# Both halves of the first expert pass's gate and up weights loaded ahead of the ring, and the second pass's products moved directly behind the first's

## Chip, cores, metric

One core of one Trainium2 chip runs the whole program. The metric is the device time of one execution in microseconds, the median over several runs.

## What is computed

An encoder trunk of two layers (DEPTH 2) on 256 tokens of 1024 channels, float32. Each layer has a mixer part (short gated convolution beside latent attention, gates, an output projection) and a mixture-of-experts part. Only the second part is touched:

```python
scores = sigmoid(h @ w_router); choose a group, then 2 of its 4 experts (16 experts)
a = silu(h @ w_e_gate[e]) * (h @ w_e_up[e])      # 1024 -> 256, each expert
routed = sum over the chosen e of combine[e] * (a @ w_e_down[e])   # 256 -> 1024
x = x + gate * (routed + shared_expert(h))
```

All 16 experts' weights are read in each layer: gate and up are 1024 x 256 and down is 256 x 1024 for each expert.

## The kernel before

**Passes.** The 16 experts of a layer are worked off in seven passes of 2, 2, 4, 2, 1, 1 and 4 experts (`PASS_EXPERTS`, L84). A pass has 128 token slots, shared by its experts. The tokens of the slots are gathered by products with a one-hot matrix into `hE` (L246), in three groups of passes, `GATHER = ((0, 2), (2, 5), (5, 7))`: group 0 serves passes 0 and 1. ScalarE and VectorE scale and shift each gathered block out of PSUM into `hE` (`modulate_gathered`, L942 and L1449). For pass i, `gate_up(i)` (L2082) multiplies the gathered tokens by the pass's gate and up weights into PSUM bank 4 + i % 2, the activation is formed on ScalarE and VectorE, `turn_act(i)` (L2111) turns it, `down(i)` (L2119) multiplies by the down weights, and `add_tokens(i)` (L2139) scatters the result to the tokens.

**TensorE's order in a layer's expert part** is written out by hand (L2153 to L2174): gate_up(0); the gather of group 1 (`gather_rest(1)`, L2043); `turn_weighted` (L2067), which turns the seven passes' combine weights, two passes at a time, into the PSUM banks of `TURN_BANKS = (5, 6, 7, 6)`; gate_up(1); the gather of group 2; turn_act(0); down(0); gate_up(2); turn_act(1); the shared expert's down products; add_tokens(0); down(1); and so on. ScalarE reads the turned weights with an accumulated sum (`read_turned`, L954, the instruction at L959) and counts `weights_read`; VectorE makes masks of them (L1562).

**Weights.** All large weights go through a ring of five slots of 2 MiB each (`ring`, `RING = 5`). The list `chunks` (L433 on) fixes their order, and the SyncE queue issues them in that order (loop at L600). Before it issues chunk n it waits until chunk n - 5 has been used:

```python
if n >= RING:
    sp.wait_ge(*chunks[n - RING][1])
load(ring[:, n % RING, :], pieces, slot_loaded[n % RING])
```

A pass's gate and up weights are one 2 MiB chunk for each of its experts ("gu", l, i, part), each cut by rows so that a chunk holds a part of the rows of all its experts. Its down weights follow one pass later ("down", l, i, half): one chunk of 2 MiB for a pass of two experts, 1 MiB for one, two of 2 MiB for four. From the shared expert on, the order is: shared; gu 0.1; gu 1.0, gu 1.1; down 0; gu 2.0 to 2.3; down 1; gu 3.0, 3.1; down 2.0, 2.1; gu 4.0; down 3; gu 5.0; down 4; gu 6.0 to 6.3; down 5; down 6.0, 6.1; then the next layer's input projection. A gate and up chunk is free when its products are done (`gu_psum`), a down chunk when down's products are done (`down_psum`). Passes 2 to 6 name their experts by load, so at gu 2.0 the queue first waits for `order_ready` (L605).

The first half of pass 0, gu 0.0, doesn't use the ring: it is loaded to `early` (L279), a piece of the scratch tile `work`, at a fixed place during attention (`EARLY_BEFORE`, L524; L617). In layer 0 the ada weights of the next layer (four chunks "ada", 3, 0 to 3) come after the attention's output projection `wo` and ahead of the shared expert; TensorE uses them at L1658.

The names `merged_ready` (the mixer's gated sum, L1316), `x_squared` (L228, scratch of the norm's squares) and `x_masked` (L259, the high bits of the normed tokens) matter only for where the new space lies.

Of the kernel before, what the change touches and what calls it, by code (L numbers as in the profile page):

```python
# [28 lines left out]
ACT = mybir.ActivationFunctionType  # L29
# [6 lines left out]
P = 128  # L36
# [22 lines left out]
def trunk(nc, x, c, positions, w_ada, b_ada, g_mix, g_ffn, w_in, conv_w, g_q_a, w_uq, g_kv_a, w_ukv,  # L59
# [49 lines left out]
    TURN_BANKS = (5, 6, 7, 6)  # L109
# [9 lines left out]
    with ExitStack() as ctx:  # L119
# [108 lines left out]
        x_squared = part(10760, T, D)  # L228
# [17 lines left out]
        hE = part(9224, C, COLS)  # L246
# [12 lines left out]
        x_masked = part(9224 + C // 2 * COLS, T, D)  # L259
# [19 lines left out]
        early = part(5128, CHUNK)  # L279
# [5 lines left out]
        early_loaded = signal("early_weights_loaded", 16 * 4)  # L285
# [238 lines left out]
        EARLY_BEFORE = lambda l: ("ada", 3 * l + 2, 3)  # L524

# [20 lines left out]
        def col(name, l, i, n=1):  # L546
            return cols[:, PRM[name, l] + i:PRM[name, l] + i + n]

# [10 lines left out]
        def _(sp):  # L559
# [40 lines left out]
            for n, (pieces, _) in enumerate(chunks):  # L600
# [100 lines left out]
        def _(act):  # L701
# [38 lines left out]
            def square_x(l, which):  # L740

                if not which and not l:
                    act.wait_ge(x_loaded.sem, 16)
                for t in range(T):
                    if which:
                        act.wait_ge(*mix_added(l, t + 1))
                    elif l:
                        act.wait_ge(*moe_added(l - 1, t + 1))
                    ins = nc.scalar.activation(x_squared[:, t, :], x_sb[:, t, :], ACT.Square, accum_out=sumsq[:, t, 0:1])
                ins.then_inc(x_squares.sem, 1)  # L750
# [55 lines left out]
            for l in range(L):  # L806
# [135 lines left out]
                def modulate_gathered(n, bank):  # L942

                    g, q = divmod(n, C)
                    at = cols_of(g)
                    act.wait_ge(*gather_psum(l, n + 1))
                    nc.scalar.activation(hE[:, q, at], psum[:, bank, 0:at.stop - at.start], ACT.Identity,
                                         bias=sh_of(l, 1)[:, q:q + 1],
                                         scale=gain[:, l % 2, 1, q:q + 1]).then_inc(hE_act.sem, 1)
# [42 lines left out]
                with act.If(listed > 0):  # L992
                    with act.Fori(0, ITERS) as j:
                        with act.If(listed > 2 * j):
                            act.wait_ge(x_gathered.sem, j + before + 1)
                            for q in range(0, C, 2):
                                ins = nc.scalar.activation(hE[:, q, 0:P],
# [18 lines left out]
        def _(ve):  # L1016
# [157 lines left out]
            for l in range(L):  # L1174
# [274 lines left out]
                def modulate_gathered(n, bank):  # L1449
# [4 lines left out]
                    nc.vector.tensor_scalar(hE[:, q, at], psum[:, bank, 0:at.stop - at.start], gain[:, l % 2, 1, q:q + 1],  # L1454
# [88 lines left out]
                for i in range(STEPS + 1):  # L1543
# [10 lines left out]
                    if i < 2:  # L1554
                        for n in range((i + 1) * C + 1, (i + 2) * C, 2):
                            modulate_gathered(n, n % 4)
                    if i == 0:
                        for b in range(4):
# [4 lines left out]
                                                    0.0, None, ALU.is_gt).then_inc(combT_ready.sem, 1)  # L1563
                    if i >= 1:
# [26 lines left out]
                with ve.If(listed > 0):  # L1591
                    with ve.Fori(0, ITERS) as j:
                        with ve.If(listed > 2 * j):
# [12 lines left out]
                            for q in range(1, C, 2):  # L1606
                                ins = nc.vector.tensor_scalar(hE[:, q, 0:P],
# [38 lines left out]
        def _(pe):  # L1646
# [165 lines left out]
            for l in range(L):  # L1812
# [269 lines left out]
                def gate_up(i):  # L2082

                    if i == 1:
                        pe.wait_ge(*weights_read(l, 1))
                    elif i >= 2:
                        pe.wait_ge(*act_ready(l, i - 1))
# [5 lines left out]
                    for part_no in range(n):  # L2093
                        if i == 0 and part_no == 0:
                            pe.wait_ge(*early_loaded(l, 16 * 4))
                            w = early
# [4 lines left out]
                        for m in range(C // n):  # L2101
# [3 lines left out]
                            for k in range(n):  # L2105
                                ins = nc.tensor.matmul(psum[k * width:(k + 1) * width, 4 + i % 2, :],  # L2106
                                                       hE[:, q, i * P + k * width:i * P + (k + 1) * width],
# [45 lines left out]
                for i in range(STEPS + 2):  # L2153
                    if i < STEPS:
                        gate_up(i)
                    if i == 0:
                        gather_rest(1)
                        turn_weighted()
                    elif i == 1:
# [17 lines left out]
                with pe.If(listed > 0):  # L2177
                    with pe.Fori(0, ITERS) as j:
                        with pe.If(listed > 2 * j):
# [17 lines left out]
                            for q in range(C):  # L2197
                                for k in range(2):
                                    w = ring[:, (first + k) % RING, :].rearrange("p (c n) -> p c n", c=C)
                                    ins = nc.tensor.matmul(psum[k * SLOTS:(k + 1) * SLOTS, 7, :],  # L2200
                                                           hE[:, q, k * SLOTS:(k + 1) * SLOTS],
# [51 lines left out]
```

## Time and profile before

| | |
|---|---|
| runs | 765.37, 765.63, 766.23 us; median 765.63 |
| profiled execution | 764.53 us |
| its span, first to last instruction | 762.6 us |
| TensorE's mean granted clock | 0.975 |
| TensorE busy | 691.6 us, 91% of the span |
| DMA | 213.80 MB, mean 280 GB/s over the span |

The rows below come from the profiled execution. Times are microseconds from the span's start. PE is TensorE's products, PEld its weight loads, DVE VectorE, ACT ScalarE, SPq the queue of SyncE, which issues the weights' transfers. A number like L2106 is a line of the kernel. The span is 1.93 us shorter than the profiled execution's own time, and that execution is 1.10 us below the median.

### The profile page before, as it was taken

The numbers are of one execution on the slowest core, as the hardware profiler recorded it, in microseconds if no ns is written. First come the engines' busy times: TensorE is split into PE (matmuls) and PEld (weight loads), VectorE is DVE, ScalarE is ACT, GpSimd is POOL, SyncE is SP. The second block draws the span as 40 slices with busy tenths as digits, with TensorE's granted clock in tenths as the row PEclk, the third lists the DMA queues.
The fourth block names the chain that finished last, engine by engine and source line by source line (L and its number), as shares of the span: only waits on it lengthen the run. The fifth ranks groups of instructions, "written<-read, shape, count | busy, mean of one in ns | idle before, by whom it ended". The sixth has DMA issues, their size and how long they took to land.

```text
span 762.6 us, 8785 instructions
## 1 busy us (share of the span) xinstructions
PE 691.6 (91%) x3278; PEld 452.8 (59%) x3278; DVE 346.2 (45%) x699; ACT 147.8 (19%) x339; POOL 29.9 (4%) x31
## 2 busy tenths in 40 slices
PE   1999997999999999969759999999999799996975
PEld 0668786888744854424236878788874385442422
DVE  2203254765634853274152035476654385326325
ACT  1202232223002232101021122122300223200111
POOL 1000030010000000000000001100200000000000
PEclk9999999999999999999989999999999999998989
DMA  8999241688996989999999243368889706999993
GB/s 268 374 340 398 101 183 42 257 338 289 363 406 220 349 292 353 365 370 356 374 385 366 71 159 111 111 227 334 322 329 344 263 15 207 332 363 373 357 370 136
DMA packets 125453, 213.80 MB, mean 280 GB/s; under 512 B 7178, under 2 KB 86112, under 8 KB 120288
## 3 DMA queue, kind: packets, MB, share of 16 engines
q1 hardware_dynamic: 122272, 211.57, 78.6%
q10 hardware_dynamic: 3136, 1.63, 1.0%
q8 instruction: 28, 0.46, 0.2%
q14 instruction: 17, 0.14, 0.1%
HBM read 212.13 MB, written 1.05 MB: 280 GB/s over the span
## 4 chain that ended last, share of the span: by engine, by line
PE 64%; SPq 16%; DVE 8%; DMA 4%; issue 3%; ACT 2%; POOL 2%; DVEq 0%; POOLq 0%; ACTq 0%
PE psum L1704 22%; SPq L597 15%; PE psum L1961 7%; PE psum L2106 5%; PE psum L1648 4%; PE psum L1780 4%; PE psum L1990 4%; PE psum L2021 4%; PE psum L2134 2%; DMA ring<-in_w_e_up 2%; PE psum L1925 2%; DMA ring<-in_w_ada 2%; POOL rstd L671 2%; PE psum L1821 1%; PE psum L2147 1%
## 5 line engine op out<-in xcount | busy, mean ns | idle before, releaser
L1704 PE MATMUL psum<-hT,ring 128*128 128x256 f32 x768 | 170.4, 380 | 0.0
L1704 PEld LDWEIGHTS psum<-hT,ring 128*128 128x128 f32 x768 | 146.2, 191 | 20.8 <-issue 0.8
L2106 PE MATMUL psum<-ring,work 128*32 128x512 f32 (+2 forms) x480 | 100.1, 628 | 17.5 <-DMA ring<-in_w_e_up 17.5
L2106 PEld LDWEIGHTS psum<-ring,work 128*32 128x32 f32 (+2 forms) x480 | 32.4, 134 | 81.1 <-issue 67.7
L1268 DVE SCALAR_TENSOR_TENSOR work<-ring,c_act,work 128x2048 f32<-128x2048 f32 x28 | 66.3, 2368 | 0.5
L1648 PE MATMUL psum<-ident,work 128*128 128x128 f32 (+2 forms) x262 | 42.4, 300 | 22.9 <-DVE work L1094 10.1
L1648 PEld LDWEIGHTS psum<-ident,work 128*128 128x128 f32 (+2 forms) x262 | 32.7, 151 | 44.0 <-issue 23.6
L1704 PE MATMUL psum<-work,ring 128*128 128x256 f32 x256 | 56.2, 380 | 1.9 <-DVE work L1257 1.1
L2134 PE MATMUL psum<-ring,work 128*32 128x512 f32 (+2 forms) x256 | 51.3, 597 | 5.4 <-DMA ring<-in_w_e_down 4.3
L1961 PE MATMUL psum<-ring,work 128*128 128x512 f32 x128 | 56.1, 594 | 0.0
L1704 PEld LDWEIGHTS psum<-work,ring 128*128 128x128 f32 x256 | 48.4, 190 | 10.1 <-DVE work L1257 2.0
L1574 DVE SCALAR_TENSOR_TENSOR w_lat<-psum,slot_weight,gate_rows 128x512 f32<-128x512 f32 x28 | 21.0, 749 | 57.5 <-PE psum L2134 57.5
L1961 PEld LDWEIGHTS psum<-ring,work 128*128 128x128 f32 x128 | 24.0, 190 | 29.5 <-issue 29.4
L1550 DVE SCALAR_TENSOR_TENSOR work<-work,psum 128x256 f32<-128x256 f32 x14 | 5.9, 421 | 72.0 <-ACT work L976 72.0
L971 ACT ACTIVATE y_high<-w_lat 128x512 fp32r<-128x512 f32 x28 | 17.7, 631 | 97.1 <-DVE w_lat L1580 97.1
L2134 PEld LDWEIGHTS psum<-ring,work 128*32 128x32 f32 (+2 forms) x256 | 16.4, 129 | 32.5 <-issue 26.1
L671 POOL TENSOR_TENSOR rstd<-mean_sq,minus_half 128x2 f32<-128x2 f32 (+2 forms) x10 | 16.5, 1653 | 364.6 <-DVE mean_sq L1084 364.6
L1780 PE MATMUL psum<-hT,ring 128*128 128x256 f32 x128 | 29.9, 384 | 0.3 <-ACT hT L781 0.3
L1990 PE MATMUL psum<-hT,ring 128*128 128x256 f32 x128 | 29.1, 383 | 0.0
L1780 PEld LDWEIGHTS psum<-hT,ring 128*128 128x128 f32 x128 | 23.8, 190 | 6.8 <-issue 3.5
L2147 PE MATMUL psum<-y_high,combT 128*128 128x512 f32 x56 | 25.2, 450 | 2.2 <-DVE y_low L1585 2.2
L1990 PEld LDWEIGHTS psum<-hT,ring 128*128 128x128 f32 x128 | 23.8, 190 | 3.8 <-issue 0.8
(241 smaller groups left out, 718.7 us busy)
## 6 DMA issues: line engine op xcount, KB each, us to landing
ring<-in_w_ada SPq DMA_DIRECT2D x20, 2048.0 KB, 9.0
ring<-in_w_in SPq DMA_DIRECT2D x12, 2048.0 KB, 9.5
ring<-in_w_e_down SPq DMA_DIRECT2D x16, 1024.0 KB, 9.9
ring<-in_w_e_gate SPq DMA_DIRECT2D x64, 256.0 KB, 5.7
ring<-in_w_e_up SPq DMA_DIRECT2D x64, 256.0 KB, 5.9
ring<-in_w_e_down SPq DMA_DIRECT2D x32, 512.0 KB, 10.0
ring<-in_w_e_gate SPq DMA_DIRECT2D x20, 512.0 KB, 9.2
ring<-in_w_e_up SPq DMA_DIRECT2D x20, 512.0 KB, 8.9
```

What stands on the lines that cost most here:

```text
L597: sp.dma_start(dst, src).then_inc(signalled.sem, 16)
L671: gp.tensor_tensor(rstd[:, 0:width], mean_sq[:, 0:width], minus_half[:, 0:width], ALU.pow) \
L1268: ins = nc.vector.scalar_tensor_tensor(out=ada_acc, in0=w[:, k, :], scalar=c_act[:, q, 0:1], in1=ada_acc, op0=ALU.mult, op1=ALU.add)
L1648: return nc.tensor.transpose(dst, src, ident[0:src.shape[0], 0:src.shape[0]])
L1704: ins = nc.tensor.matmul(psum[:, b, m * S:(m + 1) * S], w[:, q, a + m * P:a + (m + 1) * P], src[:, q, :], start=q == 0, stop=q == k - 1)
L1780: ins = nc.tensor.matmul(psum[:, FIRST_BANK[n], m * S:(m + 1) * S], w[:, k, a + m * P:a + (m + 1) * P], hT[:, q, :], start=q == 0 and m == ...
L1961: ins = nc.tensor.matmul(psum[:, 2 * t + half, :], merged[:, q, t * P:(t + 1) * P], w[:, q, :], start=q == 0, stop=q == C - 1)
L1990: ins = nc.tensor.matmul(psum[:, bank, (m % FC) * S:(m % FC + 1) * S], w[:, q, m * P:(m + 1) * P], hT[:, q, :], start=q == 0, stop=q == C - 1)
L2021: ins = nc.tensor.matmul(psum[:, bank, 0:at.stop - at.start], part_x[:, t, q * P:(q + 1) * P], onehot[:, t, at], start=start and t == 0, s ...
L2106: ins = nc.tensor.matmul(psum[k * width:(k + 1) * width, 4 + i % 2, :], hE[:, q, i * P + k * width:i * P + (k + 1) * width], w[:, k, m, :] ...
L2134: ins = nc.tensor.matmul(psum[k * width:(k + 1) * width, 7 - half, :], aT[:, q, k * width:(k + 1) * width], w[:, k * FC + q, :], start=q = ...
L2147: ins = nc.tensor.matmul(psum[:, 2 * t + half, :], combT[:, i, t * P:(t + 1) * P], part_y[:, half * BANK:(half + 1) * BANK], start=False, ...
```

## The change

The second half of pass 0's gate and up weights, gu 0.1, leaves the ring as well. `early` becomes two pieces; the second lies at 12296 to 16392 of `work`, the space that groups 1 and 2 of the gathered tokens take later (`hE` is split into one piece for each group, at the addresses that it had). It is loaded after `merged_ready(l, 4)`: in layer 0 ahead of the chunk ("ada", 3, 0), in layer 1 ahead of the shared expert's chunk. TensorE does gate_up(1) directly behind gate_up(0), and only then gathers group 1, turns the combine weights and gathers group 2. ScalarE and VectorE follow this order. `turn_weighted` uses banks 6, 7, 6, 7, since bank 5 is now taken by gate_up(1), and so it waits for ScalarE's readings ahead of its third and its fourth bank. `x_squared` and `x_masked` move to other scratch.

```diff
-    TURN_BANKS = (5, 6, 7, 6)
+    TURN_BANKS = (6, 7, 6, 7)
...
-        x_squared = part(10760, T, D)
+        x_squared = (part(16392, D), part(11272, D))
...
-        hE = part(9224, C, COLS)
+        hE_groups = [part(9224 + C * P * a, C, (b - a) * P) for a, b in GATHER]
...
-        x_masked = part(9224 + C // 2 * COLS, T, D)
+        x_masked = w_lat[:, 0:T * D].rearrange("p (t d) -> p t d", t=T)
...
-        early = part(5128, CHUNK)
+        early = (part(5128, CHUNK), part(12296, CHUNK))
...
-            for part_no in range(1 if i == 0 else 0, n):
+            for part_no in range(n if i else 0):
                 chunk(("gu", l, i, part_no), gate_up_pieces(l, i, part_no), gu_psum(l, FIRST[i] + part_no + 1))
...
+        EARLY_TOO_BEFORE = lambda l: ("ada", 3 * l + 3, 0) if l + 1 < L else ("shared", l)
...
-                        load(early, gate_up_pieces(l, 0, 0), early_loaded)
+                        load(early[0], gate_up_pieces(l, 0, 0), early_loaded[0])
+                    if n == number[EARLY_TOO_BEFORE(l)]:
+
+                        sp.wait_ge(*merged_ready(l, 4))
+                        load(early[1], gate_up_pieces(l, 0, 1), early_loaded[1])
...
-                    if i < 2:
-                        for n in range((i + 1) * C, (i + 2) * C, 2):
+                    if i == 1:
+                        for n in range(C, 2 * C, 2):
                             modulate_gathered(n, n % 4)
-                    if i == 0:
                         read_turned()
+                        for n in range(2 * C, 3 * C, 2):
+                            modulate_gathered(n, n % 4)
...
                     for b, bank in enumerate(TURN_BANKS):
-                        if b == 3:
-
-                            pe.wait_ge(*weights_read(l, 2))
+                        if b >= 2:
+
+                            pe.wait_ge(*weights_read(l, b - 1))
...
                     if i == 1:
-                        pe.wait_ge(*weights_read(l, 1))
+                        pe.wait_ge(*hE_dve(l, C // 2))
+                        pe.wait_ge(*hE_act(l, C // 2))
...
-                        if i == 0 and part_no == 0:
-                            pe.wait_ge(*early_loaded(l, 16 * 4))
-                            w = early
+                        if i == 0:
+                            pe.wait_ge(*early_loaded[part_no](l, 16 * 4))
+                            w = early[part_no]
...
-                    if i == 0:
+                    if i == 1:
                         gather_rest(1)
                         turn_weighted()
-                    elif i == 1:
                         gather_rest(2)
                         pe.wait_ge(*weights_read(l, 4))
```

VectorE's loop changes as ScalarE's does: group 1, then its four masks, then group 2, all at i == 1.

## Rows read from the trace of the kernel before

**Rows 1.** The page: busy time by engine, and the chain that ended last

```profile
PE 691.6 (91%) x3278; PEld 452.8 (59%) x3278; DVE 346.2 (45%) x699; ACT 147.8 (19%) x339; POOL 29.9 (4%) x31
...
PE 64%; SPq 16%; DVE 8%; DMA 4%; issue 3%; ACT 2%; POOL 2%; DVEq 0%; POOLq 0%; ACTq 0%
```

**Rows 2.** The waits, both layers: TensorE's for gate and up weights (total, times, longest)

```profile
PE psum L2106 <- DMA ring<-in_w_e_up: 17.5, 5, 4.2
```

**Rows 3.** The timeline of TensorE, layer 0's experts (start, length, instructions, idle before)

```profile
272.21 0.62 PE L2021 MATMUL psum<-onehot,x_low 128*128 128x384 f32 x2
...
277.88 1.47 PE L1648 MATMUL psum<-ident,work 128*128 128x128 f32 x12
280.13 0.44 PE L1648 MATMUL psum<-ident,work 128*128 128x128 f32 x2 [0.79 <-ACT w_lat L959]
280.51 7.09 PE L2106 MATMUL psum<-ring,work 128*64 128x512 f32 x32
...
292.41 3.65 PE L2134 MATMUL psum<-ring,work 128*64 128x512 f32 x16 [0.56 <-ACT work L985]
296.00 7.07 PE L2106 MATMUL psum<-ring,work 128*32 128x512 f32 x64
...
372.33 2.67 PE L2106 MATMUL psum<-ring,work 128*32 128x512 f32 x16 [4.07 <-DMA ring<-in_w_e_up]
```

**Rows 4.** The timeline of SyncE's queue: last gu 2.3 piece, then down 1, layers 0 and 1

```profile
293.08 0.44 SPq L597 DMA_DIRECT2D ring<-in_w_e_up  x1
296.10 1.76 SPq L597 DMA_DIRECT2D ring<-in_w_e_down  x2
...
659.46 1.84 SPq L597 DMA_DIRECT2D ring<-in_w_e_down  x2
```

**Rows 5.** Windows around down 1's issue, both layers; last columns clock, DMA share, GB/s

```profile
284.33:296.10 11.77, 11.21 (x70) 6.32 (x70) 4.47 (x9) 3.39 (x7) 0.00 (x0) 1.00 0.93 293
296.10:298.50 2.40, 2.40 (x24) 0.70 (x27) 2.11 (x4) 0.90 (x2) 0.00 (x0) 1.00 1.11 351
298.50:372.00 73.50, 62.60 (x284) 25.39 (x276) 27.96 (x71) 7.83 (x16) 0.00 (x0) 0.98 1.08 365
...
647.69:659.46 11.77, 11.20 (x70) 6.32 (x70) 4.47 (x9) 3.39 (x7) 0.00 (x0) 1.00 0.87 280
659.46:662.00 2.54, 2.54 (x28) 0.74 (x31) 2.12 (x4) 0.90 (x2) 0.00 (x0) 1.00 1.11 356
```

**Rows 6.** Windows that begin at the issue of a transfer into an idle queue

```profile
235.52:239.00 3.48, 3.48 (x36) 1.09 (x40) 1.55 (x3) 1.15 (x2) 0.51 (x1) 1.00 0.65 198
...
554.22:557.00 2.78, 1.51 (x13) 0.68 (x11) 0.42 (x1) 1.09 (x2) 0.00 (x0) 1.00 0.61 162
...
284.33:287.00 2.67, 2.67 (x15) 0.86 (x12) 0.00 (x0) 0.00 (x0) 0.00 (x0) 1.00 0.60 176
```

**Rows 7.** Half-microsecond windows behind the issue at 235.52; nothing moved before the first

```profile
236.50:237.00 0.50, 0.50 (x8) 0.13 (x4) 0.45 (x1) 0.02 (x1) 0.00 (x0) 1.00 0.75 102
...
238.00:238.50 0.50, 0.50 (x12) 0.18 (x8) 0.17 (x1) 0.13 (x2) 0.01 (x1) 1.00 1.09 387
```

**Rows 8.** The timeline of ScalarE: first and last of 14 reads, then group 2

```profile
278.51 0.38 ACT L959 ACTIVATE w_lat<-psum 128x256 f32<-128x256 f32 x1 [0.46 <-PE psum L1648]
...
280.93 0.24 ACT L959 ACTIVATION_READ_ACCUMULATOR w_lat<-psum 128x1 f32 x1
...
288.31 0.56 ACT L947 ACTIVATE work<-psum,mod_cols,gain 128x256 f32<-128x256 f32 x1 [0.22 <-PE psum L2021]
```

**Rows 9.** Timelines of VectorE, SyncE's queue and TensorE: merged sum, ada issues and use

```profile
207.16 0.69 DVE L1315 SCALAR_TENSOR_TENSOR work<-work 128x512 f32<-128x512 f32 x1
...
206.42 14.10 SPq L597 DMA_DIRECT2D ring<-in_w_ada  x4
...
235.42 7.08 PE L1658 MATMUL psum<-ring,c_act 128*32 128x512 f32 x64
```

**Rows 10.** The window of the ada loads, layer 0

```profile
208.50:229.00 20.50, 20.50 (x58) 8.81 (x57) 8.11 (x8) 0.18 (x1) 1.60 (x2) 1.00 0.96 401
```

More of the change, by code:

```diff
@@ L276, in trunk @@
         weighted_x = listing[:, 1280:1536].rearrange("p (t e s) -> p t e s", t=T, e=2)
-        early = part(5128, CHUNK)
+        early = (part(5128, CHUNK), part(12296, CHUNK))
         psum = ctx.enter_context(nc.psum_tensor("psum", [P, 8, BANK], F32))
         slot_loaded = [signal(f"slot{i}_loaded") for i in range(RING)]
-        early_loaded = signal("early_weights_loaded", 16 * 4)
+        early_loaded = [signal(f"early_weights{i}_loaded", 16 * 4) for i in range(2)]
         x_loaded = signal("x_loaded")
@@ L547, in col, with gathered @@
             return cols[:, PRM[name, l] + i:PRM[name, l] + i + n]
+        def gathered(q, a, n):
+            g = [i for i in range(3) if GATHER[i][0] * P <= a < GATHER[i][1] * P][0]
+            a -= GATHER[g][0] * P
+            return hE_groups[g][:, q, a:a + n]
         def cols_of(g):
@@ L748, in square_x @@
                         act.wait_ge(*moe_added(l - 1, t + 1))
-                    ins = nc.scalar.activation(x_squared[:, t, :], x_sb[:, t, :], ACT.Square, accum_out=sumsq[:, t, 0:1])
+                    ins = nc.scalar.activation(x_squared[t], x_sb[:, t, :], ACT.Square, accum_out=sumsq[:, t, 0:1])
                 ins.then_inc(x_squares.sem, 1)
@@ L946, in modulate_gathered @@
                     act.wait_ge(*gather_psum(l, n + 1))
-                    nc.scalar.activation(hE[:, q, at], psum[:, bank, 0:at.stop - at.start], ACT.Identity,
+                    nc.scalar.activation(hE_groups[g][:, q, :], psum[:, bank, 0:at.stop - at.start], ACT.Identity,
                                          bias=sh_of(l, 1)[:, q:q + 1],
@@ L996, in _ @@
                             for q in range(0, C, 2):
-                                ins = nc.scalar.activation(hE[:, q, 0:P],
+                                ins = nc.scalar.activation(gathered(q, 0, P),
                                                            psum[:, 4 + q % 2, (q // 2) * P:(q // 2 + 1) * P],
@@ L1453, in modulate_gathered @@
                     ve.wait_ge(*gather_psum(l, n + 1))
-                    nc.vector.tensor_scalar(hE[:, q, at], psum[:, bank, 0:at.stop - at.start], gain[:, l % 2, 1, q:q + 1],
+                    nc.vector.tensor_scalar(hE_groups[g][:, q, :], psum[:, bank, 0:at.stop - at.start], gain[:, l % 2, 1, q:q + 1],
                                             sh_of(l, 1)[:, q:q + 1], ALU.mult, ALU.add).then_inc(hE_dve.sem, 1)
@@ L1553, in _ @@
                                                        op0=ALU.mult, op1=ALU.mult).then_inc(act_ready.sem, 1)
-                    if i < 2:
-                        for n in range((i + 1) * C + 1, (i + 2) * C, 2):
+                    if i == 1:
+                        for n in range(C + 1, 2 * C, 2):
                             modulate_gathered(n, n % 4)
-                    if i == 0:
                         for b in range(4):
@@ L1563, in _ @@
                                                     0.0, None, ALU.is_gt).then_inc(combT_ready.sem, 1)
+                        for n in range(2 * C + 1, 3 * C, 2):
+                            modulate_gathered(n, n % 4)
                     if i >= 1:
@@ L1606, in _ @@
                             for q in range(1, C, 2):
-                                ins = nc.vector.tensor_scalar(hE[:, q, 0:P],
+                                ins = nc.vector.tensor_scalar(gathered(q, 0, P),
                                                               psum[:, 4 + q % 2, (q // 2) * P:(q // 2 + 1) * P],
@@ L2155, in _ @@
                         gate_up(i)
-                    if i == 0:
+                    if i == 1:
                         gather_rest(1)
                         turn_weighted()
-                    elif i == 1:
                         gather_rest(2)
@@ L2200, in _ @@
                                     ins = nc.tensor.matmul(psum[k * SLOTS:(k + 1) * SLOTS, 7, :],
-                                                           hE[:, q, k * SLOTS:(k + 1) * SLOTS],
+                                                           gathered(q, k * SLOTS, SLOTS),
                                                            w[:, q, :], start=q == 0, stop=q == C - 1)
```

2 lines of the change are left out of this document (1 added, 1 removed).

## The prediction

> **What bounds the kernel now.** I read the page first: TensorE is busy for 91% of the span, but the chain that ended last runs through SyncE's queue for 16% and through transfers for 4% [rows 1]. The reader is to see that "busy" doesn't settle it: some stage is bound by loading. The list of waits says which: TensorE waits for gate and up weights 17.5 us in 5 waits, over both layers [rows 2]. In TensorE's timeline there is none up to the start of pass 2 at 296.00; the last one in layer 0 ends at 372.33, after 4.07 us idle [rows 3]. The windows then show the stretch that the weights bound: from 298.5 to 372.0 the DMA share is 1.08 at 365 GB/s [rows 5], with no gap. So the end of a layer's expert part is the moment at which this stream of weights began, plus its bytes at 365 GB/s, plus a tail. TensorE has slack inside the stream and none ahead of it.
>
> What starts the stream is in SyncE's timeline: the queue has issued the last piece of gu 2.3 at 293.08 and then stands until 296.10, when it issues down 1 [rows 4]. That is the end of down(0) on TensorE, which began at 292.41 and took 3.65 us [rows 3]: down 1 is the fifth chunk behind down 0 and takes its slot. Everything later stands behind it in the queue.
>
> **The change, part by part.**
>
> *Bytes ahead of the stream.* gu 0.1, 2 MiB in each layer, is loaded elsewhere. But down 1 still follows down 0 by five chunks, and so does every chunk behind it follow its own; only the order ahead of it changes. gate_up(1) now starts at 272.21, where the gather of group 1 started, and not at 280.51: 8.3 us sooner [rows 3]. Its halves end at 275.7 and 279.2 and free the slots for gu 2.2 and gu 2.3. These 4.19 MB take 11.9 us at 351 GB/s [rows 5], so with a restart they land about 289.3; the 6.8 us up to 296.1 would hold 2.4 MB more, should gu 2.1 still be in flight. All of pass 2 then lands before down(0) ends, and the queue stands idle until 296.1. The 2 MiB are saved, but they are spent in that idle time. What remains is the backlog: at 296.10 the kernel before still had part of gu 2.2 and gu 2.3 in flight. Issued from 284.33 into a queue that had run empty, they are 2 x 2,097,152 bytes = 4.19 MB. By 296.10 there had moved 293 GB/s x 11.77 us = 3.45 MB [rows 5]; 0.75 MB were left, at 351 GB/s 2.1 us. So down 1's first bytes moved effectively at 298.2. Layer 1: 280 x 11.77 = 3.30 MB, 0.90 left, at 356 GB/s 2.5 us, hence 662.0 for an issue at 659.46 [rows 4, 5].
>
> *What takes its place.* After the change down 1 goes into an idle queue, and a restart costs time too. Behind the issue at 235.52 there moved 198 x 3.48 us = 0.69 MB by 239.0, 1.78 us at the full 387 GB/s: 1.7 us lost. Behind 554.22, 162 x 2.78 = 0.45 MB, 1.1 us at the ada stream's 401 GB/s: 1.7 us lost. Behind 284.33, 176 x 2.67 = 0.47 MB, 1.3 us at 351: 1.3 us lost [rows 5 to 7, 10]. I take 1.7, since the first two restarts have pieces of 1 MiB as down 1 has; the third has 256 KiB. Bounds: 1.0 us, when the first bytes move (236.5 behind 235.52), and 2.5 us, when the full rate is first reached (238.0) [rows 7]. Gain: layer 0 2.1 - 1.7 = 0.4 us, layer 1 2.5 - 1.7 = 0.8 us, together 1.2 us; by the bounds (2.1 - 1.0) + (2.5 - 1.0) = 2.6 us at best, (2.1 - 2.5) + (2.5 - 2.5) = -0.4 us at worst. The Trainium skill (DMA: Bandwidth & Descriptors, "Anatomy of one DMA") speaks against this change here: it fits a fixed cost of about 2.0 us to each transfer on GpSimd's path, whatever its size. By 2.0 us the gain would be an estimated 0.1 + 0.5 = 0.6 us; the restarts of this trace lie below it.
>
> *TensorE's path to down(0).* This term counts in full, since down 1's issue follows it. The same products run in another order; only the waits can differ. Before, counted from the start of the turns at 277.88: three banks in 1.47 us, then 0.79 idle until ScalarE has read the second bank, then the last bank; gate_up(1) begins at 280.51, 2.63 us behind the start [rows 3]. After: two banks, a wait for the first bank's reading, the third bank, a wait for the second bank's reading, the last bank. ScalarE reads seven blocks from 278.51 to 281.17, 0.36 us apart [rows 8], so the first bank is read 1.5 us behind the start of the turns and the second 2.2 us. The third bank's 0.5 us fits between them, and the last bank waits for the same reading as before: again 2.63 us. Behind it, group 2's fifth block waits for ScalarE's first block of that group. ScalarE gets to it when the seven reads are over, 3.3 us behind the start, and needs 0.56 us for it [rows 8]; TensorE reaches the fifth block at 2.63 + 4 x 0.5 = 4.6 us (eight blocks and a turn between 287.5, the end of gate_up(1), and 291.85, where it idles ahead of down(0)). That leaves over 0.6 us to spare. VectorE's four masks end in the same place. I put this part at nothing, between -0.1 and 0.3 us a layer; the 0.56 us idle ahead of down(0) stays [rows 3].
>
> *The early load and its wait.* In layer 0 SyncE waits for the merged sum at 207.85 (207.16 + 0.69), 1.4 us past the ada issue at 206.42, then issues four more pieces; the four ada chunks stand behind them [rows 9]. They ended about 229.0 at 401 GB/s [rows 10]; 2.10 MB more at that rate are 5.2 us, so the last lands about 235.7. TensorE takes them in turn from 235.42, the last one at three quarters of 7.08 us, 240.7 [rows 9]. The cover is 5.0 us; every us beyond it would be a us of TensorE's. In layer 1 the shared expert's chunks stand behind the same wait, with the output projection and the norm between them and their use. Nothing on the path.
>
> *The rest* (scratch moved, one semaphore more, the one-hot products later) has the same instructions of the same sizes: nothing.
>
> Sum: 1.2 us less. The profiled execution takes 764.53 us and should then take 763.3; the median is 765.63, 1.1 us above it, and gives 764.4.
>
> **The rivals.**
>
> *The bytes count in full.* If the stream to the layer's end were simply 2 MiB shorter, each layer would lose 2.10 MB / 365 GB/s = 5.7 us, the median 11.5 us: 754.1. For it: the loading bound [rows 2, 5]. Against it: the stream's first issue waits for TensorE and not for bytes [rows 3, 4]. Chance 0.04.
>
> *The restart is cheap.* With the 1.0 us of the first bytes, or less, the gain is 2.6 us or more: 763.0 or below. For it: 4 KiB rows and two pieces 0.4 us apart. Against it: all three restarts lose 1.3 us or more [rows 6]. Chance 0.10. The Trainium skill (DMA: Bandwidth & Descriptors, "Specifications") gives about 0.6 us to the first byte on SyncE's queue, by which an estimate of the gain would be 1.5 + 1.9 = 3.4 us; this trace has 1.0 us.
>
> *Slower: ScalarE's reads come to lie bare on TensorE.* The place is the two waits in `turn_weighted` and group 2's fifth block, now all behind the seven reads. Wholly bare these are 2.66 us a layer (278.51 to 281.17) [rows 8], which down 1's issue inherits: 5.3 - 1.2 = 4.1 us more, 769.7. It decides from 1.4 us a layer on, (1.2 + 1.5) / 2. Against it: the 0.6 us to spare above, and that the last wait is the old one. Chance 0.08.
>
> *The ada chunks come too late* in layer 0, slower by what exceeds the 5.0 us of cover: with the early load at half the rate, another 5.2 us and so about nothing; worse only with more. Chance 0.03.
>
> **How the numbers follow.** My forecast, restart against backlog, has 0.75: 764.4 us, from 763.0 to 766.0 by its bounds. A measurement of this kernel tells about 0.2%, 1.5 us, from no change. A gain over that needs a restart of 1.55 us or less in both layers; of the forecast's 0.75 I give that 0.22 and no change 0.53. Faster: 0.22 + 0.10 + 0.04 = 0.36. Slower: 0.07 of the reads and 0.02 of the ada chunks, 0.09. Same: the rest, 0.55. The range takes in the forecast's bounds and the nearer half of the cheap restart: 762.6 to 766.1.
>
> **What would show it.** Right: gate_up(1) directly behind gate_up(0); the DMA share near zero for some us ahead of 296, and likewise ahead of 659; down 1 issued within 0.3 us of the old times; its bytes 0.4 and 0.8 us sooner; TensorE's waits for gate and up weights still about 16 us. Wrong: down 1 issued over 0.5 us later or earlier; the last wait of a layer gone; a wait at L1658 for ada weights; a wait at group 2's fifth block; or a stream that has gaps of its own further on.

## The result, and the profile after

| | before | changed |
|---|---|---|
| median of 5 runs each | 765.82 us | 761.92 us |
| lowest and highest | 765.37, 766.23 | 761.64, 764.16 |
| ratio | | 0.9957, 95% interval 0.9942 to 0.9972 |
| profiled execution, its span | 764.53, 762.6 | 763.04, 761.0 |
| the same again, medians of 29 and of 12 runs | 765.29 | 762.82, ratio 0.9966 (0.9952 to 0.9981) |

By the two ratios the change makes the kernel faster by 0.34 to 0.43%; by the medians it gains 3.9 and 2.5 us. The five runs of the kernel before are the three that the forecast started from and two more. The forecast was 764.4 us with a range from 762.6 to 766.1; the first median lies 0.7 us below the range, the second just inside it. The profiled execution of the changed kernel is 1.1 us slower than its median, that of the kernel before 1.3 us faster than its own, so the two spans differ by 1.6 us alone. The stages are therefore compared one by one.

The page of the changed kernel (busy time by engine), beside [rows 1]:

```profile
PE 692.1 (91%) x3278; PEld 453.4 (60%) x3278; DVE 346.2 (45%) x699; ACT 148.0 (19%) x339; POOL 29.9 (4%) x31
```

Nothing in it tells the two kernels apart. Nor does TensorE's wait for the gate and up weights in the list of waits, beside [rows 2]:

```profile
PE psum L2121 <- DMA ring<-in_w_e_up: 18.0, 6, 4.2
```

The stream still bounds the expert part; it only begins and ends sooner. The timeline of TensorE in layer 0 (start, length, instructions, idle before), beside [rows 3]:

```profile
265.68 7.09 PE L2121 MATMUL psum<-work 128*64 128x512 f32 x32
272.60 7.04 PE L2121 MATMUL psum<-ring,work 128*64 128x512 f32 x32
279.57 0.62 PE L2035 MATMUL psum<-onehot,x_low 128*128 128x384 f32 x2
...
284.88 0.51 PE L2035 MATMUL psum<-onehot,x_high 128*128 128x384 f32 x2
285.23 1.03 PE L1662 MATMUL psum<-ident,work 128*128 128x128 f32 x8
286.76 1.17 PE L1662 MATMUL psum<-ident,work 128*128 128x128 f32 x6 [0.49 <-ACT w_lat L971]
287.69 0.48 PE L2035 MATMUL psum<-onehot,x_low 128*128 128x256 f32 x2
...
292.55 3.65 PE L2149 MATMUL psum<-ring,work 128*64 128x512 f32 x16 [0.56 <-ACT work L998]
296.13 7.07 PE L2121 MATMUL psum<-ring,work 128*32 128x512 f32 x64
...
371.72 3.59 PE L2121 MATMUL psum<-ring,work 128*32 128x512 f32 x16 [4.09 <-DMA ring<-in_w_e_up]
```

gate_up(1) starts directly behind gate_up(0), at 272.60. The rest follows in the new order, and the 0.56 us idle ahead of down(0) stays. The queue of SyncE, beside [rows 4]:

```profile
296.23 0.89 SPq L605 DMA_DIRECT2D ring<-in_w_e_down  x2
...
660.14 0.89 SPq L605 DMA_DIRECT2D ring<-in_w_e_down  x2
```

down 1 is still issued at the end of down(0). The windows around it (the last three columns are the granted clock, the DMA share and GB/s), beside [rows 5]:

```profile
291.50:297.00 5.50, 4.94 (x29) 1.79 (x31) 2.85 (x5) 1.40 (x3) 0.00 (x0) 1.00 0.01 3
...
655.50:661.00 5.50, 4.93 (x32) 1.78 (x34) 2.93 (x5) 1.31 (x3) 0.00 (x0) 1.00 0.01 3
...
296.70:297.20 0.50, 0.50 (x12) 0.14 (x7) 0.50 (x1) 0.00 (x0) 0.00 (x0) 1.00 0.00 0
297.20:297.70 0.50, 0.50 (x8) 0.13 (x4) 0.46 (x2) 0.00 (x0) 0.00 (x0) 1.00 1.58 123
297.70:298.20 0.50, 0.50 (x8) 0.13 (x4) 0.47 (x1) 0.47 (x1) 0.00 (x0) 1.00 0.27 41
298.20:298.70 0.50, 0.50 (x8) 0.13 (x4) 0.22 (x1) 0.16 (x1) 0.00 (x0) 1.00 0.90 369
298.70:299.20 0.50, 0.50 (x12) 0.17 (x8) 0.00 (x0) 0.00 (x0) 0.00 (x0) 1.00 1.03 426
...
298.50:371.70 73.20, 62.73 (x284) 25.39 (x276) 27.96 (x71) 7.84 (x16) 0.00 (x0) 0.98 1.08 366
```

The transfers stand idle for some five us ahead of down 1, in both layers. Behind its issue at 296.23 nothing moves for 1.0 us, and the full rate comes at about 298.7. By 299.2 there have moved (123 + 41 + 369 + 426) x 0.5 us = 0.48 MB, which take 1.3 us at 366 GB/s; 2.97 us have passed, so the restart costs 1.7 us up to there. Behind it the stream runs at the rate that it had before, without a gap.

Two stretches make up a layer's expert part. The first runs from the start of gate_up(0) to down 1's issue and is set by TensorE. The second runs from there to the end of the last wait for weights and is set by the stream. In us, from the timelines of TensorE and SyncE, layers 0 and 1:

| profile of | first stretch | second stretch |
|---|---|---|
| the kernel before | 30.90, 30.90 | 76.23, 76.75 |
| the changed kernel | 30.55, 30.54 | 75.49, 75.57 |
| difference | -0.35, -0.36 | -0.74, -1.18 |

The windows over the second stretch tell what it lost. The kernel before, then the changed kernel:

```profile
296.10:372.33 76.23, 65.00 (x304) 26.09 (x304) 30.08 (x75) 8.73 (x18) 0.00 (x0) 0.98 1.08 365
659.46:736.21 76.75, 66.17 (x305) 26.50 (x304) 30.08 (x75) 8.73 (x18) 0.00 (x0) 0.95 1.08 366
```

```profile
296.23:371.72 75.49, 65.00 (x305) 26.10 (x305) 30.08 (x75) 8.75 (x18) 0.00 (x0) 0.98 1.06 358
660.14:735.71 75.57, 65.67 (x304) 26.44 (x305) 30.08 (x75) 8.74 (x18) 0.00 (x0) 0.95 1.06 358
```

In layer 0 the kernel before moved 365 GB/s x 76.23 us = 27.8 MB there and the changed kernel 27.0 MB, in layer 1 28.1 and 27.1 MB. The 0.80 and 1.04 MB less are an estimated 2.2 and 2.8 us at 366 GB/s. The lower mean rate, 358, holds the restart: it takes about 1.5 and 1.6 us of that back. Each of these four is good to about 0.2 us, since the rates are rounded to 1 GB/s.

The sum of the differences is 2.6 us, close to the 2.5 us between the medians of the larger sets of runs. Why the two spans differ by 1.6 only lies outside these stretches, where TensorE has the same instructions in both kernels. The expert part begins at 265.20 before and at 265.68 after, and in layer 1 at 628.56 and 629.60; from the end of layer 0's scatter (391.76 and 391.24) to there the changed kernel loses 1.56 us in this execution, and in the tail of layer 1 it wins 1.16 (from the last wait to the end of the scatter 20.58 and 19.42). The last section shows what these are.

### The profile page after: what moved, and what is told of

It reads as the page before. It is cut to its first block, busy times and chain, and to the rows that moved or that the text cites. A ratio compares the mean times of both kernels' runs of the same rounds, so it can differ in the third digit from the quotient of the medians.

```text
span 761.0 us, 8785 instructions
## 1 busy us (share of the span) xinstructions
PE 692.1 (91%) x3278; PEld 453.4 (60%) x3278; DVE 346.2 (45%) x699; ACT 148.0 (19%) x339; POOL 29.9 (4%) x31
## 4 chain that ended last, share of the span: by engine, by line
PE 64%; SPq 16%; DVE 8%; DMA 4%; issue 3%; ACT 2%; POOL 2%; DVEq 0%; POOLq 0%; ACTq 0%
PE psum L1718 22%; SPq L605 15%; PE psum L1975 7%; PE psum L2121 4%; PE psum L1662 4%; PE psum L1794 4%; PE psum L2004 4%; PE psum L2035 4%; PE psum L2149 2%; DMA ring<-in_w_e_up 2%; PE psum L1939 2%; POOL rstd L683 2%; DMA ring<-in_w_ada 2%; PE psum L1835 2%; PE psum L1779 1%
## 5 line engine op out<-in xcount | busy, mean ns | idle before, releaser
L2121 PE MATMUL psum<-ring,work 128*32 128x512 f32 (+2 forms) x448 | 92.0, 626 | 18.0 <-DMA ring<-in_w_e_up 18.0
L2121 PEld LDWEIGHTS psum<-ring,work 128*32 128x32 f32 (+2 forms) x448 | 30.2, 134 | 77.4 <-issue 64.1
L2149 PE MATMUL psum<-ring,work 128*32 128x512 f32 (+2 forms) x256 | 51.3, 597 | 3.5 <-DMA ring<-in_w_e_down 2.4
L2149 PEld LDWEIGHTS psum<-ring,work 128*32 128x32 f32 (+2 forms) x256 | 16.4, 129 | 30.6 <-issue 26.1
```

The lines of the kernel that those rows point to most:

```text
L2149: ins = nc.tensor.matmul(psum[k * width:(k + 1) * width, 7 - half, :], aT[:, q, k * width:(k + 1) * width], w[:, k * FC + q, :], start=q = ...
```

## Experiments

The first theory (A) is the prediction's with one term more, which came from the result, the shorter way to down 1: the end of a layer follows down 1's issue, the early 2 MiB by themselves bring nothing, and the gain comes from the order of TensorE, by a shorter way to down 1 and by an empty queue there. The rivals stand in the expectations. Kernels that ran together share their runs of the kernel before. From reorder_alone on, a diff is against the changed kernel where nothing else is said.

**twin**: the changed kernel unchanged, with more runs, to size the gain.

> The changed kernel once more, unaltered, beside the others. In its first profile the two expert parts were 2.6 us shorter than before (0.36 us a layer on TensorE up to the end of down(0), 0.74 and 1.18 us a layer in the stream of weights behind down 1's issue), while the span was 1.6 us shorter and the runs lay between 761.64 and 764.16 us. If the expert parts are the gain and the rest is where TensorE's clock falls and rises around its waits, a second profile has again 0.36 us a layer up to down(0) and about 0.7 to 1.2 us a layer behind it, and another sum of the rest; median 761.5 to 764 us. If the 2 MiB that are loaded early count by themselves, the stretch from down 1's issue to the last expert weights must be shorter by far more than 1.2 us in some profile.

Measured: 762.82 us (12 runs, 761.38 to 764.18) against 765.29 (29 runs, 762.55 to 768.34), ratio 0.9966 (0.9952 to 0.9981). Stretches: 30.54, 30.53 and 75.63, 75.50. The gain is about 2.5 us.

**reorder_alone**: the new order of the products, gu 0.1 back in the ring.

```diff
-            for part_no in range(n if i else 0):
+            for part_no in range(1 if i == 0 else 0, n):
...
-                    if n == number[EARLY_TOO_BEFORE(l)]:
-
-                        sp.wait_ge(*merged_ready(l, 4))
-                        load(early[1], gate_up_pieces(l, 0, 1), early_loaded[1])
...
-                        if i == 0:
+                        if i == 0 and part_no == 0:
```

> The second half of pass 0's weights stays in the ring; only the order changes: gate_up(1) directly behind gate_up(0). Theory A, down 1's issue decides: gu 2.1, 2.2 and 2.3 are issued at about 272, 276 and 279 us in layer 0 and have landed by about 292, the queue is empty when down 1 is issued at 296, and the time is that of the changed kernel, within 1 us of it. Theory B, the bytes loaded early are the gain: the time is that of the kernel before, 765.8 us, within 0.5 us.

Measured: 762.72 us (12 runs), ratio 0.9967 (0.9952 to 0.9981); stretches 30.54, 30.54 and 75.58, 75.62. The order alone has the whole gain, and the early load adds nothing to it. The window of this kernel (columns as above) shows why gu 0.1 in the ring does no harm:

```profile
289.00:295.78 6.78, 6.21 (x42) 3.66 (x44) 3.18 (x7) 2.38 (x5) 0.00 (x0) 1.00 0.84 265
```

The 2 MiB fill the time in which the changed kernel's transfers stand idle, and down 1 is issued into an all but empty queue here too, at 295.78.

**early_load_alone**: both halves loaded early, TensorE's old order and banks.

```diff
-    TURN_BANKS = (6, 7, 6, 7)
+    TURN_BANKS = (5, 6, 7, 6)
...
-                    if i == 1:
+                    if i == 0:
                         gather_rest(1)
                         turn_weighted()
+                    elif i == 1:
                         gather_rest(2)
```

(ScalarE's and VectorE's loops and the waits of the turns go back with it.)

> Both halves of pass 0's weights are loaded early, but TensorE, ScalarE and VectorE keep the old order. Theory A: gu 2.2 and gu 2.3 are issued at 284 and 288 us as before, the same 2 us of backlog stand ahead of down 1, and the time is that of the kernel before, 765.8 us, within 0.8 us. Theory B: the time is that of the changed kernel, about 762, or better, since the stream is 2 MiB shorter.

Measured: 765.32 us (12 runs), ratio 1.0003 (0.9988 to 1.0017). The queue of SyncE and a window of this kernel:

```profile
285.36 0.37 SPq L605 DMA_DIRECT2D ring<-in_w_e_gate  x1
...
293.78 0.42 SPq L605 DMA_DIRECT2D ring<-in_w_e_up  x1
297.12 0.89 SPq L605 DMA_DIRECT2D ring<-in_w_e_down  x2
```

```profile
285.30:297.12 11.82, 11.25 (x70) 6.31 (x70) 4.46 (x9) 3.39 (x7) 0.00 (x0) 1.00 0.90 288
```

gu 2.2's first piece here waits for gate_up(1) as it did in the kernel before [rows 4, 5], and down 1 for down(0): 30.89, 30.90, and behind it 76.50, 77.23. Two MiB less in the ring for each layer, and no time is gained: the issues set the time and not the bytes. This refutes the rival by which the bytes count in full. It also has the new places in `work`, so these bring nothing either.

**backlog_back**: the changed kernel, but SyncE holds gu 2.2 back until 15 blocks of tokens are gathered, so that part of gu 2.2 and 2.3 is again in flight when down 1 is issued. TensorE's order stays.

```diff
+                for l in range(L):
+                    if n == number["gu", l, 2, 2]:
+                        sp.wait_ge(*gather_psum(l, 15))
                 if n >= RING:
```

> The changed kernel, but SyncE holds gu 2.2 back until TensorE has gathered the seventh block of group 1, at about 284.5 us in layer 0, which is as far ahead of down 1's issue as it was in the kernel before. TensorE's new order stays. It parts the gain in two. If backlog against restart is worth about 1.1 us a layer and TensorE's path to down(0) 0.36 us a layer: from gate_up(0) to down 1's issue 30.5 us as in the changed kernel (30.9 before), from there to the last expert weights 76.2 to 77.2 us as before (75.5 in the changed kernel), and the median about 0.7 us under the kernel before. If the stretch behind down 1 is shorter for another reason (the order of the products, the addresses), it stays at 75.5 us and the median 2.5 us under the kernel before.

Measured: 764.45 us (12 runs), ratio 0.9992 (0.9979 to 1.0004). Stretches: 30.54, 30.53 and 76.62, 76.58. The queue of this kernel:

```profile
284.57 0.37 SPq L605 DMA_DIRECT2D ring<-in_w_e_gate  x1
...
292.77 0.51 SPq L605 DMA_DIRECT2D ring<-in_w_e_up  x1
295.93 0.89 SPq L605 DMA_DIRECT2D ring<-in_w_e_down  x2
```

This parts the two terms: the first stretch keeps its gain, the second goes back to what it was. By the medians about 1 us of the gain is left (765.50 against 764.45), where the first stretch has 0.7 us; since the interval of the ratio takes in 1, the stretches carry this and not the time.

**banks_alone** and **gather1_between** ask where the 0.36 us of the first stretch come from. banks_alone is the kernel before with the new banks and waits of the turns:

```diff
-    TURN_BANKS = (5, 6, 7, 6)
+    TURN_BANKS = (6, 7, 6, 7)
...
-                        if b == 3:
-
-                            pe.wait_ge(*weights_read(l, 2))
+                        if b >= 2:
+
+                            pe.wait_ge(*weights_read(l, b - 1))
```

> The kernel before with nothing changed but the banks of the turns (6, 7, 6, 7) and the wait that the third bank then has. The point is the stretch from gate_up(0)'s start to down 1's issue, 30.90 us in the kernel before and 30.54 in the changed one. Theory A (0.17 us of the 0.36 come from the turns: with a wait ahead of the third bank TensorE is already at work when the second bank's reading ends, and the last pair follows without a stall of its own): 30.73 us, and 2.46 us from the turns' start to the next products where the kernel before has 2.63. Theory B (the turns are quicker because of where they stand, not because of their banks): 30.90 and 2.63. The stream behind down 1's issue stays at 76 to 77 us by both, and the time within 0.2% of the kernel before.

gather1_between is the changed kernel with the gather of group 1 back between the two passes' products:

```diff
+                    if i == 0:
+                        gather_rest(1)
                     if i == 1:
-                        gather_rest(1)
                         turn_weighted()
```

(ScalarE's and VectorE's loops follow.)

> The changed kernel with the gather of group 1 back between gate_up(0) and gate_up(1), the turns staying behind gate_up(1). Theory A (the remaining 0.13 us come from the two passes' products lying behind each other, where a switch to other products in between costs it): gate_up(0) to down 1's issue 30.67 us, from 30.62 to 30.72. Theory B (the products' seam is nothing of its own, and all comes with the turns): 30.54. gate_up(1) then starts about 5.7 us later than in the changed kernel, at about 278.3, so its halves free the slots of gu 2.2 and 2.3 some 5.6 us later, at about 281.8 and 285.3; by both theories part of gu 2.3 is still to come when down 1 is issued, so that the stream behind it lies between 75.5 and 76.5 us.

Measured, one profile each: first stretch 30.89, 30.92 in banks_alone and 30.84, 30.86 in gather1_between. Second stretch 75.92, 76.41 and 76.68, 76.34. Times, one run each: 766.09 and 765.74 beside 762.37 for a single run of the kernel before; from single runs of a kernel that spreads over 6 us nothing is read. My Theory A missed in both. For banks_alone the other theory holds, and 0.17 us don't come from the banks: the turns' start to the next products is 2.62 us there. For gather1_between neither size holds: moving the gather out from between the passes gains 0.30 us of the 0.36, not 0.13; the other 0.06 I can't place. TensorE's timeline of gather1_between:

```profile
277.71 0.51 PE L2037 MATMUL psum<-onehot,x_high 128*128 128x384 f32 x2
278.15 7.09 PE L2123 MATMUL psum<-ring,work 128*64 128x512 f32 x32
285.17 1.10 PE L1664 MATMUL psum<-ident,work 128*128 128x128 f32 x8
286.75 1.17 PE L1664 MATMUL psum<-ident,work 128*128 128x128 f32 x6 [0.49 <-ACT w_lat L971]
287.68 0.48 PE L2037 MATMUL psum<-onehot,x_low 128*128 128x256 f32 x2
```

The passes' products have tile 128*64, the gathers and the turns 128*128. Each row of the gather begins 0.35 us behind the one before it, but gate_up(1) begins 0.44 us behind the last one, and the turns behind gate_up(1) take 1.10 us where they take 1.03 behind a gather. Where the products change and the tile stays, from the gather to the turns in the changed kernel, the next row begins 0.35 us behind as within the gather (284.88 to 285.23). So the time lies at the changes of tile: from gate_up(0) to down(0) there are four in the kernel before and in gather1_between, two in the changed kernel. What TensorE does at such a change no row shows. The Trainium skill (TensorEngine Tiling (Array Packing), "Key Properties") says that a change of tiling mode drains TensorE; these rows agree, with 0.30 to 0.36 us for two changes.

The second stretch of gather1_between doesn't fit theory A. Its queue had run all but dry when down 1 was issued, as the first us behind the issue shows (350 GB/s in the kernel before, 0 in the changed one):

```profile
296.22:297.22 1.00, 1.00 (x12) 0.32 (x16) 1.00 (x2) 0.28 (x1) 0.00 (x0) 1.00 0.13 38
```

Yet the stretch is as long as with a backlog, in layer 0 longer than the 76.5 us expected. gu 3.0 goes out 2.9 us behind down 1 there and not 2.2, and from the fourth to the eighth us behind the issue the transfers run at 326 and 328 GB/s in the two layers, where the changed kernel has 401 and 399. That is 0.3 MB or 0.8 us a layer, of the 1.2 and 0.8 us that the stretch is longer. What slows them is not shown.

**down0_first** uses the cause: if down(0)'s end starts the stream, down(0) is moved ahead of the gathers and the turns.

```diff
-    TURN_BANKS = (6, 7, 6, 7)
+    TURN_BANKS = (4, 5, 4, 5)
...
                         gate_up(i)
+                    if 1 <= i <= STEPS:
+                        turn_act(i - 1)
                     if i == 1:
+                        down(0)
                         gather_rest(1)
+                        pe.wait_ge(*act_ready(l, 2))
                         turn_weighted()
                         gather_rest(2)
                         pe.wait_ge(*weights_read(l, 4))
-                    if 1 <= i <= STEPS:
-                        turn_act(i - 1)
...
-                    if 1 <= i <= STEPS:
+                    if 2 <= i <= STEPS:
                         down(i - 1)
```

(ScalarE copies the turned activation ahead of group 1.)

> The changed kernel with turn_act(0) and down(0) directly behind gate_up(1), ahead of the gathers of groups 1 and 2; the combine weights are turned into banks 4, 5, 4, 5. Theory A: the slot of down 0 is free at about 284 us, down 1 follows gu 2.3 without a gap and has landed when gu 2.0's slot is free at 298; gu 3.0 then opens the stream from an idle queue at about 298, its bytes move from 299.5 on, and they moved from about 303.1 in the changed kernel. So 3.6 us a layer less, 7.2 us in all: 753.5 to 756 us. Theory B, the stream has a length of bytes only: no change against the changed kernel.

Measured: 756.73 us (4 runs, 755.76 to 758.29), ratio 0.9885 (0.9859 to 0.9911). First stretch 20.75, 20.27; second 82.50, 83.03. From gate_up(0) to the last wait these are 103.25 us in layer 0 where the changed kernel needs 106.04. Its queue and windows:

```profile
287.55 1.81 SPq L605 DMA_DIRECT2D ring<-in_w_e_down  x2
299.52 0.39 SPq L605 DMA_DIRECT2D ring<-in_w_e_gate  x1
```

```profile
288.00:296.00 8.00, 7.43 (x54) 6.92 (x54) 4.44 (x9) 5.59 (x19) 0.00 (x0) 1.00 1.07 380
...
297.00:301.00 4.00, 4.00 (x40) 1.45 (x43) 3.48 (x7) 1.20 (x2) 0.00 (x0) 1.00 0.30 36
```

The issue is 10 us sooner, but only 2.8 us a layer remain at the end, and the time lies 0.7 us above what A expected. down(0) ends at 285.3, and down 1 doesn't wait for it any more: it goes out directly behind the last piece of gu 2.3. The next chunk behind down 1, gu 3.0, waits for gate_up(2), which still stands behind both gathers; it is issued at 299.52, and the transfers idle there instead.

**down0_first_gather2_late** is down0_first with the gather of group 2 moved behind gate_up(2) as well (the diff is against down0_first).

```diff
                         gate_up(i)
+                    if i == 2:
+                        gather_rest(2)
...
                         turn_weighted()
-                        gather_rest(2)
```

(Its scaling on ScalarE and VectorE moves to i == 2.)

> As down0_first, and the gather of group 2 goes behind gate_up(2). In down0_first the queue was empty from 297 to about 301 us in layer 0, between down 1's landing and gu 3.0, which waits for gu 2.0's slot. Theory A: gate_up(2) starts 3.9 us sooner, gu 3.0 is issued at about 295.5 while down 1 is still in flight, no restart is left, and each layer loses 3.5 to 4 us more: 748 to 750.5 us. Theory B, the stretch from 298 on is as long as its bytes, so nothing that frees slots sooner helps: 756.7 us as down0_first. Against both: TensorE meets its own work where it waited, and the gain is half.

Measured: 752.54 us (5 runs, 751.92 to 754.56), ratio 0.9842 (0.9818 to 0.9865), the fastest kernel here. Its median lies 4.2 us below that of down0_first, about half of what A expected; measured by each kernel's distance from its own runs of before (8.6 and 11.8 us) it is 3.3 us. gate_up(2) begins at 293.24, after a wait for ScalarE's reading, and gu 3.0 is issued at 295.38. Few bytes move around that issue, so a restart was left, where A had none:

```profile
293.24 7.07 PE L2124 MATMUL psum<-ring,work 128*32 128x512 f32 x64 [0.78 <-ACT w_lat L971]
```

```profile
295.00:297.00 2.00, 2.00 (x24) 0.64 (x20) 1.93 (x4) 0.84 (x2) 0.00 (x0) 1.00 0.29 102
```

**same_without_early_load** is down0_first_gather2_late with gu 0.1 in the ring as in reorder_alone (the diff is against the former):

```diff
-            for part_no in range(n if i else 0):
+            for part_no in range(1 if i == 0 else 0, n):
...
-                        load(early[1], gate_up_pieces(l, 0, 1), early_loaded[1])
```

> As down0_first_gather2_late, with the second half of pass 0's weights back in the ring. Theory A, as the time of down 1's issue is set by TensorE, and gu 2.1 to gu 2.3 now land at about 291 instead of 290: within 1 us of down0_first_gather2_late. Theory B: with a queue that runs without a gap the 2 MiB count at last, and it is up to 5.7 us a layer slower than that.

Measured: 754.16 us (4 runs, 753.67 to 754.49), ratio 0.9860 (0.9835 to 0.9884), on the same chip as the one before. This is 1.6 us slower where A expected at most 1 us, a miss. First stretch 24.14, 21.69, second 78.35, 79.91: in layer 0 down 1 goes out at 288.86 and not at 285.55, in both kernels directly behind the last piece of gu 2.3 and after the end of down(0) (283.3 and 284.2). From gate_up(0) to the last wait it takes 0.8 us more in layer 0 and 0.5 in layer 1. So the early load, worth nothing in the changed kernel, seems to be worth something where down 1 waits for the pieces ahead of it and not for down(0). This is one profile of each; the two intervals overlap, and so do the runs, by two of the faster kernel.

## Why the prediction missed

*What bounds the kernel, and what starts the stream: right.* down 1 follows the end of down(0) in every kernel that has down(0) in its old place, and early_load_alone shows that the bytes ahead of it don't count there. Where down(0) is moved ahead, down 1 moves too, until the pieces of gu 2.3 hold it.

*Bytes ahead of the stream: right.* gate_up(1) starts behind gate_up(0), the transfers idle ahead of 296 and of 660, and the 2 MiB are spent there.

*TensorE's path to down(0): the step that failed.* I put it "at nothing, between -0.1 and 0.3 us a layer", because the same products run in another order and "only the waits can differ". The waits are not where the time went: the 0.56 us ahead of down(0) stay, and the wait inside the turns shrank from 0.79 to 0.49 us, but banks_alone has the same 0.49 and gains nothing. From the turns to the next products I had 2.63 us again; they took 2.46 (285.23 to 287.69), and 2.62 in banks_alone. The order itself is worth 0.35 us a layer: 30.90 became 30.55, and in all profiles with down(0) behind the gathers the kernels with the old order have 30.89 to 30.92, those with the new one 30.53 to 30.55. Two changes of tile fell away; gather1_between gives back 0.30 of it. The row that could have told it stood in the trace of before: the first gather behind the products, at 272.21, takes 0.62 us for its two instructions [rows 3], and those behind it 0.51. This makes 0.7 us over both layers, and lies outside the bound that I gave.

*Backlog against restart: right in kind, too small.* The two stretches behind down 1 lost 0.74 + 1.18 = 1.9 us instead of 0.4 + 0.8 = 1.2. By the bytes of the stretches both sizes were off by little: the backlog is an estimated 2.2 and 2.8 us where I had 2.1 and 2.5, and the restart took about 1.5 and 1.6 us where I had 1.7 twice. Over the three profiles with the new order and an empty queue (75.49 to 75.63, 75.50 to 75.62) and the three with the old one (75.92 to 76.50, 76.41 to 77.23) the difference lies between 1.1 and 2.7 us, with 1.9 from the means. The forecast lies in that span, at its lower end. backlog_back shows the kind: the same path, the late issue of gu 2.2, and the stretches are 76.62 and 76.58. gather1_between shows that there is more to this stretch: with the queue all but dry it takes 76.68 and 76.34 us, so an empty queue alone doesn't make it short. That part is open. The Trainium skill (DMA: Bandwidth & Descriptors, "Anatomy of one DMA") has about 2.0 us as the fixed cost of a transfer on GpSimd's path; the restarts here, on SyncE's queue, lie below it.

*The early load and its wait: right.* There is no wait for ada weights at the later line of L1658, and none at group 2's fifth block. The rivals by which ScalarE's reads come to lie bare, or the ada chunks come late, did not happen; nor did the restart come cheap, although the time came out as if it had.

*One sign misled.* I named down 1 over 0.5 us later as a sign of being wrong, counted from the span's start. In layer 1 it went out at 660.14 where it was 659.46, 0.68 us later, yet from gate_up(0) it is 0.36 us sooner: the parts ahead of it had taken longer in this execution.

*The numbers.* 0.7 + 1.9 = 2.6 us, where I had 1.2. From the median of three runs of before (765.63) this is 763.0, still inside the range, and the median of twelve runs, 762.82, is inside it too; that the median of five came out below it is luck. I took the spread of before from three runs 0.9 us apart; 29 runs of it lie between 762.55 and 768.34, and five runs of the changed kernel had their median 0.9 us below that of twelve. A gain of over 0.2% had 0.36 and no change 0.55: with the term of the path added, faster would have been the likeliest.

## What to carry to other kernels

Where a queue issues in order and each transfer waits for a slot, ask which instruction frees the slot that starts the bound stream, and move that instruction: loading 2 MiB sooner brought nothing by itself, the same bytes in a better order 2.5 us, and with the freeing product moved ahead of work that can wait it was 8.6 us in all, 11.8 us with a second such move. Then ask for the next gap: with down(0) moved ahead, gu 3.0 was the chunk that waited. When products are put in another order, count the changes of tile as well as the waits.

## What the runs showed of the hardware

The granted clock falls to its 1.2 GHz level (0.50) at the same places of both kernels, around waits of TensorE of 4.0 to 5.5 us, but it begins at a different moment and stays there for a different time in each execution, so that the mean over the same stretch differs. The windows (columns as above), first of the kernel before:

```profile
603.00:611.00 8.00, 6.06 (x36) 4.13 (x37) 4.91 (x9) 2.32 (x5) 0.74 (x1) 0.79 0.52 212
...
735.00:744.00 9.00, 7.79 (x29) 3.75 (x30) 0.84 (x2) 0.77 (x2) 0.00 (x0) 0.62 1.05 390
```

and of the changed kernel:

```profile
603.00:611.00 8.00, 5.80 (x32) 3.92 (x32) 4.13 (x9) 2.10 (x6) 0.74 (x1) 0.57 0.42 165
...
735.00:744.00 9.00, 8.29 (x33) 4.31 (x34) 1.63 (x4) 0.77 (x2) 0.00 (x0) 0.81 1.04 389
```

TensorE's timeline has the same work in both, transposes behind a wait of 4.67 us and the last gate and up products of layer 1 behind one of 4.04 us. The kernel before:

```profile
604.82 3.04 PE L1648 MATMUL psum<-ident,work 128*128 128x128 f32 x16 [4.67 <-DVE work L1094]
...
736.21 3.64 PE L2106 MATMUL psum<-ring,work 128*32 128x512 f32 x16 [4.04 <-DMA ring<-in_w_e_up]
```

The changed kernel:

```profile
605.20 3.65 PE L1662 MATMUL psum<-ident,work 128*128 128x128 f32 x16 [4.67 <-DVE work L1107]
...
735.71 2.48 PE L2121 MATMUL psum<-ring,work 128*32 128x512 f32 x16 [4.04 <-DMA ring<-in_w_e_up]
```

The last products took 3.64 and 2.48 us, which is the whole difference of 1.16 us between the two tails. The transposes went the other way, 3.04 and 3.65 us, and so did products of the second layer's mixer at 401 us (11.41 and 12.31 us): together 1.5 of the 1.56 us that the changed kernel lost between its expert parts. Each such difference is 0.6 to 1.2 us, so two single executions of these kernels can lie 2 us apart with nothing changed. Over the 29 runs of the kernel before the time goes down as the mean granted clock goes up (from 0.964 to 0.981, correlation -0.67), so the clock holds part of the spread of the runs, and not all of it.
